# A two-layer streaming encoder: the second layer's first mixer groups are interleaved into the last down projection of the first layer

## What was changed

The last down projection of layer 0 gets a list of twelve steps, one of which is put behind each run of matmuls of an output tile: the small stage B of group 0, stage B of group 1, attention of group 0 and the four folds of the pooling map. While the list runs, the down projection holds PSUM banks 0 to 3, and the steps have the other four. After it, layer 1 starts with stage B of group 2 and attention of group 1.

For this the mixer tiles are laid out anew. Units `kv q pin eg0 brp` come first, with the tables, and are loaded during the last up-projection; `bra eg1 eg2 eg3 out0 out1` lie behind the small tiles and are loaded after the down projection. `sph` has a tile for each layer, both loaded at the start. The order in which up-projection units are loaded behind a mixer changes with the layout, in both layers. In the scheduler's model of transfers one of over 1,000,000 bytes gets 3.5 shares where it had 1 (GpSimd's queue keeps 2).

```diff
-                queues.setdefault(e, []).append([..., 2.0 if e == "pool" else 1.0])
+                queues.setdefault(e, []).append([..., 2.0 if e == "pool" else 3.5 if op.size > 1000000 else 1.0])
...
+        mixw("kv", "q", "pin", "eg0", "brp")
+        expAB = [su("m", f"exp{i}", [128, 8, 128], F32) for i in range(2)]
...
+        mixw("eg1", "eg2", "eg3", "bra", "out0")
+        qT = su("m", "qT", [128, 4, 512], BF16, rows("qT", 4, 1024))
...
+        mixw("out1")
...
-        def ffn_down(l, g, before_batch, extra=None):
+        def ffn_down(l, g, before_batch, extra=None, fill=()):
             NN = g.NN
-            slots = {}
+            slots, fill, held = {}, list(fill), bool(fill)
...
-                bks = [PB.get() for _ in range(4)]
+                bks = [PB.take(b) for b in range(4)] if held else [PB.get() for _ in range(4)]
...
+                        if fill:
+                            for s in fill.pop(0):
+                                s()
-                        if h == 1 and c == 2 and extra is not None:
+                        if h == 1 and c == 0 and extra is not None:
...
-        FFN_AFTER = {0: ["up2"], 1: ["up3"], 2: ["up4"], 3: ["up5"]}
-        MIX_AFTER = {i: [n] for i, (n, _) in enumerate(MIX_UNITS)}
+        FFN_AFTER = {0: ["up2"], 1: ["up5"], 2: ["up6"], 3: ["up3", "up4"]}
+        MIX_EARLY = {3: "kv", 5: "q", 7: "pin", 9: "eg0", 11: "brp"}
+        MIX_LATE = ["bra", "eg1", "eg2", "eg3", "out0", "out1"]
...
+        def begin_1():
+            g0, g1 = mg[1][0:2]
+            main = [lambda: stage_B_small(1, g0), lambda: pool_map(1)] + parts_B(1, g1)
+            att = att_steps(1, g0) + [[lambda g=g: fold_pool(1, g)] for g in range(4)]
+            out = [[prelude_1, main[0]], [main[1], main[2]]]
+            for i, p in enumerate(main[3:]):
+                out.append(att[i] + [p])
+            return out + att[len(main) - 3:]
...
-                stage_B_small(1, gs[0])
-                pool_map(1)
-                folds = [[]] + [[lambda g=g: fold_pool(1, g)] for g in range(4)]
-                stage_B(1, gs[1], att_steps(1, gs[0]))
-                stage_B(1, gs[2], merged(att_steps(1, gs[1]), folds))
+                load_w(1, *MIX_LATE)
+                stage_B(1, gs[2], att_steps(1, gs[1]))
                 i0 = 1
...
-                ffn_down(l, g, before, mix_norm(1, mg[1][2]) if end else None)
+                ffn_down(l, g, before, mix_norm(1, mg[1][2]) if end else None, begin_1() if end else ())
```

More of the change, by code:

```diff
@@ L308, in arrange @@
             if op.kind == "dma":
-                queues.setdefault(e, []).append([free[e] + DMA_START, float(op.size), op, 2.0 if e == "pool" else 1.0])
+                queues.setdefault(e, []).append([free[e] + DMA_START, float(op.size), op, 2.0 if e == "pool" else 3.5 if op.size > 1000000 else 1.0])
             else:
@@ L452, in get, with take @@
         return b
+    def take(self, b):
+        assert b not in self.busy
+        self.busy.add(b)
+        return b
     def pair(self):
@@ L545, in build_nc @@
         ident = sb("ident_s", [128, 128], BF16)
+        sph = [None, sb("sph1", [128, 4, 16], F32)]
         hists = [sb(f"hists{l}", [128, NCH, 2], F32) for l in range(2)]
@@ L567, in build_nc, with mixw @@
         wt = {}
[L568 to L574, removed]
+        sizes = dict(MIX_UNITS)
+        def mixw(*ns):
+            for n in ns:
+                if n == "brp":
+                    rs = [(f"w_brp{g}", g * 2048, (g + 1) * 2048) for g in range(4)]
+                else:
+                    rs = [("w_" + n, 0, sizes[n] * 2)]
+                wt[n] = su("m", "w_" + n, [128, sizes[n]], BF16, rs)
+        mixw("kv", "q", "pin", "eg0", "brp")
+        expAB = [su("m", f"exp{i}", [128, 8, 128], F32) for i in range(2)]
         for n, sz in FFN_UNITS[:11]:
@@ L598, in build_nc @@
         xn = [xn0, xn1]
-        qT = su("m", "qT", [128, 4, 512], BF16, rows("qT", 4, 1024))
         dT1 = su("m", "dT1", [128, 4, 512], BF16, rows("dT1_", 4, 1024))
-        aT = [su("m", f"aT{i}", [128, 4, 512], BF16) for i in range(2)]
         PT = [su("m", f"PT{i}", [128, 2, 1024], BF16, rows(f"PT{i}_", 2, 2048)) for i in range(2)]
-        dT = [su("m", "dT0", [128, 4, 512], BF16, rows("dT0_", 4, 1024)), dT1]
-        kT = [su("m", f"kT{i}", [128, 512], BF16) for i in range(2)]
-        Vw = [su("m", f"Vw{i}", [128, 4, 2, 66], BF16, rows(f"Vw{i}_", 4, 264)) for i in range(2)]
         pinb = [su("m", f"pinb{i}", [128, 528], F32, [(f"pinb{i}h", 0, 64), (f"pinb{i}", 64, 2112)]) for i in range(3)]
         win = [su("m", f"win{i}", [128, 528], F32) for i in range(2)]
+        tg = [[su("m", f"tg{a}{i}", [128, 512], F32) for i in range(2)] for a in range(2)]
+        srt = [over(f"srt{i}", f"tg0{i}", 0, [128, 512], F32, "b", [(f"srt{i}", 0, 2048)]) for i in range(2)]
+        sq = [over(f"sq{i}", f"tg1{i}", 0, [128, 512], BF16, "b", [(f"sq{i}", 0, 1024)]) for i in range(2)]
         atok = [su("m", f"atok{i}", [128, 512], BF16) for i in range(2)]
@@ L611, in build_nc @@
         rden = su("m", "rden", [128, 8], F32)
[L612 to L615, removed]
+        kT = [su("m", f"kT{i}", [128, 512], BF16) for i in range(2)]
+        Vw = [su("m", f"Vw{i}", [128, 4, 2, 66], BF16, rows(f"Vw{i}_", 4, 264)) for i in range(2)]
         wpt = [su("m", f"wpt{l}", [128, 512], BF16) for l in range(2)]
@@ L618, in build_nc @@
         Vcache = su("m", "Vcache", [128, 2, 66], BF16)
-        sph = su("m", "sph", [128, 4, 16], F32)
         kg0 = su("m", "kg0", [128, HALO + TS], BF16)
@@ L622, in build_nc @@
         Vsam = su("m", "Vsam", [128, 2, 66], BF16)
+        sph[0] = su("m", "sph0", [128, 4, 16], F32)
         o32 = su("m", "o32", [128, 128], F32)
@@ L634, in build_nc @@
         resS = su("m", "resS", [128, KT, 18], F32, rows("resS", 4, 144))
-        su("m", "padF", [128, 1952], BF16)
+        mixw("eg1", "eg2", "eg3", "bra", "out0")
+        qT = su("m", "qT", [128, 4, 512], BF16, rows("qT", 4, 1024))
+        aT = [su("m", f"aT{i}", [128, 4, 512], BF16) for i in range(2)]
+        dT = [su("m", "dT0", [128, 4, 512], BF16, rows("dT0_", 4, 1024)), dT1]
+        mixw("out1")
+        su("m", "padF", [128, (END - 8192 - place["m"]) // 2], BF16)
         mixT = su("m", "mixT", [128, KT, 512], BF16, rows("mixT", KT, 1024))
-        xst0 = over("xst0", "padE", 0, [128, KT, HALO + TS], F32, "s", rows("xst0_", 4, 8 * (HALO + TS)))
+        xst0 = over("xst0", "mixT", 8192 - 8 * 4 * (HALO + TS), [128, KT, HALO + TS], F32, "s", rows("xst0_", 4, 8 * (HALO + TS)))
         xst1 = over("xst1", "qT", 0, [128, KT, 512], F32, "s", rows("xst1_", 4, 4096))
@@ L1017, in b_stores, with parts_B, step, ends @@
                 dma(po_o[l], phist[:, :, :], [f"ph{j}" for j in range(4)], [], "misc_out", True)
+        def parts_B(l, G):
+            def step(j):
+                b_pool(l, G, 3 - j)
+                b_query(l, G, j)
+            def ends():
+                qk_flush()
+                b_values(l, G, 2)
+                b_stores(l, G)
+            return [lambda: b_keys(l, G)] + [lambda j=j: step(j) for j in range(4)] + [lambda: b_values(l, G, 0, 2), ends]
         def stage_B(l, G, fill=()):
             fill = list(fill)
-            def filler():
-                if fill:
+            for i, p in enumerate(parts_B(l, G)):
+                p()
+                if i < 5 and fill:
                     for s in fill.pop(0):
                         s()
[L1027 to L1038, removed]
+            for st in fill:
+                for s in st:
+                    s()
         def v_tile(X, xr, c, n, dst, rn, o):
@@ L1070, in stage_B_small @@
             act(pS[:, :, 34:50], src[:, :, 18:34], ACTF.Copy, pr(bk), pn)
-            copy("pool", pS[:, :, 18:34], sph[:, :, :], ["sph"], pn)
+            copy("pool", pS[:, :, 18:34], sph[1][:, :, :], ["sph1"], pn)
             PB.put(bk)
@@ L1427, in ffn_down @@
                     extra.load(2); extra.load(3)
+            assert not fill
             if l == 0:
@@ L1459, in tables, with tables_late @@
         def tables(l, after=()):
-            if l == 1:
-                dma(sph[:], sph_d[l], [], ["sph"], "c5")
             dma(expAB[0][:], expA_d, list(after), ["exp0"], "c2")
             dma(expAB[1][:], expB_d, [], ["exp1"], "c3")
+            if l == 0:
+                tables_late(l)
+        def tables_late(l):
             dma(wraw[l][0], wpt_d[l], [], [wraw[l][1]], "c8")
@@ L1489, in build_nc @@
         dma(invc[:], invc_d, [], ["invc"], "c4", eng="sp")
-        dma(sph[:], sph_d[0], [], ["sph"], "c5", eng="sp")
+        dma(sph[0][:], sph_d[0], [], ["sph0"], "c5", eng="sp")
         dma(wraw[0][0], wpt_d[0], [], [wraw[0][1]], "c8", eng="sp")
         dma(pv[:, PVL:], pvec[:, PVL:], [], ["pv1"], "c0", eng="sp")
+        dma(sph[1][:], sph_d[1], [], ["sph1"], "c5", eng="sp")
         dma(expAB[0][:], expA_d, [], ["exp0"], "c2", eng="sp")
@@ L1531, in build_nc @@
         b_values(0, G0)
```

(29 more changed lines are left out.)

## What the kernel has to compute

```python
for l in range(2):                                   # D = 1024, D_FF = 2816
    xn   = rms_norm(x, norm_mix[l])
    q, k, v, pin, gates = split(xn @ w_in[l])        # 512 | 128 | 128 | 512 | 2048
    a    = sliding_window_attention(rms(q), rms(k), v, sinks[l])   # own 64-frame chunk + 2 before
    pl   = pool_mixer(pin, w_pool[l], pool_scale[l])               # trailing means over 2/4/8/16
    g    = sigmoid(gates + gate_bias[l])
    x    = x + (g[0] * (a @ w_br_attn[l]) + g[1] * (pl @ w_br_pool[l])) @ w_out[l]
    h    = conv3(rms_norm(x, norm_ffn[l]) @ w_up[l])               # causal, depthwise
    gate, val = split(h)
    x    = x + (gelu(gate) * val) @ w_down[l]
```

## Baseline

| What | Value |
|---|---|
| time, median of 3 runs | 3307.49 us (3305.22 to 3328.27) |
| time of the profiled execution | 3305.36 us |
| span of its slowest core | 3303.5 us |
| TensorE matmul busy | 3256.2 us (99%) |
| VectorE / ScalarE / GpSimd busy | 2132.8 / 1567.3 / 1010.8 us |

### Profiler output for the unedited kernel

The page is one execution under the profiler, slowest core; times in us unless marked ns, Lnnn a source line. Parts: engine busy times, 40 slices in busy tenths (PEclk is TensorE's granted clock), DMA queues, the critical chain, the costliest instruction groups (busy, mean ns, idle before and its releaser), DMA issues.

```text
span 3303.5 us, 53818 instructions; the slowest of 8 cores (3294.2 to 3303.5 us)
## 1 busy us (share of the span) xinstructions
PE 3256.2 (99%) x17835; PEld 1598.9 (48%) x17835; DVE 2132.8 (65%) x3379; ACT 1567.3 (47%) x2557; POOL 1010.8 (31%) x1151
## 2 busy tenths in 40 slices
PE   7999999999999999999998999999999999999999
PEld 3644444444444444444444444444455555555554
DVE  5656566657766776668656656565568666686665
ACT  4544444435544464436544444443346544465443
POOL 4322222114432243314442222221233332233211
PEclk8999999999999999999999999999999999999999
DMA  9665554565343234323552222222641122111211
GB/s 200 110 122 115 115 115 103 120 198 171 75 111 85 68 69 111 91 68 81 172 170 33 78 77 77 77 77 105 192 156 41 57 69 69 41 48 51 69 46 46
DMA packets 147617, 320.44 MB, mean 97 GB/s; under 512 B 26352, under 2 KB 85520, under 8 KB 140624
## 3 DMA queue, kind: packets, MB, share of 16 engines
q1 hardware_dynamic: 132896, 211.67, 20.9%
q0 software_dynamic: 6592, 56.79, 11.6%
q10 hardware_dynamic: 7856, 48.53, 4.2%
HBM read 304.18 MB, written 115.41 MB: 127 GB/s over the span
## 4 chain that ended last, share of the span: by engine, by line
PE 95%; DMA 2%; DVE 1%; issue 1%; ACT 1%; POOL 0%; SPq 0%; DVEq 0%; ACTq 0%; POOLq 0%
PE psb L663 93%; PE psb L669 2%; DMA pv<-pvec 1%; DMA xsl<-xT 0%; PE psb L1175 0%; ACT psb L675 0%; DVE PT L678 0%; SPq L688 0%; DMA sph<-sph 0%; ACT srt L675 0%; DVE xn L681 0%; DMA xsl<-x 0%; POOL win L678 0%; ACT pinb L675 0%; POOL sqx L678 0%
## 5 line engine op out<-in xcount | busy, mean ns | idle before, releaser
L663 PE MATMUL psb<-xn,w_up 128*128 128x482 bf16 (+3 forms) x6336 | 1259.2, 362 | 0.0
L663 PEld LDWEIGHTS psb<-xn,w_up 128*128 128x128 bf16 x6336 | 619.9, 98 | 636.0
L678 POOL TENSOR_TENSOR actT<-ug,uv 128x480 bf16<-128x480 f32 (+3 forms) x360 | 425.0, 1180 | 1096.7 <-ACT ug L675 959.0
L681 DVE SCALAR_TENSOR_TENSOR ug<-psb,pv,ug 128x480 f32<-128x480 f32 (+3 forms) x792 | 557.3, 704 | 127.8 <-ACT ug L675 43.4
L663 PE MATMUL psb<-actT,w_dn 128*128 128x480 bf16 (+3 forms) x3168 | 631.3, 361 | 0.0
L681 DVE SCALAR_TENSOR_TENSOR uv<-psb,pv,uv 128x480 f32<-128x480 f32 (+3 forms) x792 | 556.6, 703 | 63.8 <-ACT uv L675 15.1
L675 ACT ACTIVATE ug<-psb,pv 128x480 f32<-128x480 f32 (+3 forms) x396 | 290.8, 734 | 536.1 <-PE psb L663 525.2
L663 PE MATMUL psb<-xn,w_eg 128*128 128x512 bf16 x2048 | 472.0, 380 | 1.4 <-DVE w_brp L685 1.4
L663 PEld LDWEIGHTS psb<-actT,w_dn 128*128 128x128 bf16 x3168 | 310.0, 98 | 315.5
L675 ACT ACTIVATE uv<-psb,pv 128x480 f32<-128x480 f32 (+3 forms) x396 | 292.1, 738 | 179.8 <-PE psb L663 179.5
L675 ACT ACTIVATE tg<-psb,hgb 128x512 f32<-128x512 f32 (+2 forms) x288 | 185.5, 649 | 334.1 <-PE psb L663 326.0
(11 more groups left out here) (169 smaller groups left out, 2564.3 us busy)
## 6 DMA issues: line engine op xcount, KB each, us to landing
wb<-wun POOLq DMA_DIRECT2D x42, 1024.0 KB, 11.5
xsl<-x SPq DMA_DIRECT2D x68, 512.0 KB, 5.7
xm<-xsl SPq DMA_DIRECT2D x64, 512.0 KB, 5.5
xsl<-xT SPq DMA_DIRECT2D x58, 512.0 KB, 6.6
w_up<-wb ACTq DMA_DIRECT2D x22, 1024.0 KB, 5.8
xsl<-xm SPq DMA_DIRECT2D x28, 482.0 KB, 7.8
xsl<-xm SPq DMA_DIRECT2D x28, 480.0 KB, 5.9
x<-xsl SPq DMA_DIRECT2D x28, 480.0 KB, 3.7
```

What stands on the lines that cost most here:

```text
L663: S.op("pe", lambda e: e.matmul(out=out, lhsT=lhsT, rhs=rhs, start=start, stop=stop), reads=reads, writes=writes)
L678: S.op(eng, lambda e: e.tensor_tensor(out=out, in0=a, in1=b, op=op), reads=reads, writes=writes)
L681: S.op("dve", lambda e: e.scalar_tensor_tensor(out=out, in0=a, scalar=s, in1=b, op0=op0, op1=op1), reads=reads, writes=writes)
```

## Measured

The changed kernel took 3298.9 us (median of 14 runs, 3296.9 to 3306.5 us). The forecast was 13 us.

A forecast was written before the change was run, and what follows sets the result against it. The prediction took TensorE to bound the kernel, with some 24 us to be had at the layer turn. Savings of 6.2, 5 and 2 us summed to 13 us, giving 3294 us, range 3284 to 3307.

The forecast's parts named there:

- TensorE bounds the kernel; only the turn can give time back: Whole kernel: TensorE idles 0.9 us in 1400, so only some 24 us at the layer turn are to be had.
- Idle time and lost clock in one core's rows sum to a gain of 13 us: From 1700 to 1800 us: 17.35 us idle and at most 6.8 us of clock, of which 13 us are saved.
- The waits of the first 20 us are saved wholly by the dense down projection: First 20 us of the turn: idle time and lost clock wholly saved, 6.2 us.
- Group 1's attention keeps idling because it lacks the folds between: Second and third windows: only some two fifths, 5 us, of 9.1 us idle and 3.4 us of clock saved.
- The late weights cause little waiting, since only the first is needed soon: Behind the down projection: six units, 35 us of transfer, only the first needed by the first gate tile, some 25 us later.
- The new order elsewhere acts on stretches that are already full: Outside the turn: new order and layout act on stretches already full; no size given.
- The way to the other side: At the turn: four held banks, TensorE's fixed order and late weights cost 20 us, about 3315 us; slower by over 1%: 0.03.

## Looking back

### Why the forecast was too large, point by point

**What made the kernel faster.** The turn from layer 0 to layer 1 (from the first matmul of layer 0's last down projection to the last one of layer 1's group 1 output projection) became 8.4 us shorter in the mean of the cores (179.8 to 171.4 us). The start (up to the first gate matmul) was 2.5 us later in the profiled execution and the rest the same. Two parts of the change shorten the turn, and each does nearly all of it alone: the steps of layer 1 among the down projection's matmuls, and the four folds of the pooling map moved ahead of group 1's attention. The table has the mean turn in us, with the shares and the loads of the changed kernel ("computing steps" are the twelve without their small loads; "behind" leaves some 80 of 264 small matmuls inside, which the scheduler drew there):

| | folds beside group 1's attention | folds ahead of it |
|---|---|---|
| computing steps behind the down projection | 178.5 | 172.2 |
| computing steps inside the down projection | 172.7 | 171.4 |

The interleaving alone takes 5.8 us off, moving the folds of the pooling map ahead of group 1's attention 6.3 us, both 7.1 us; the upper left corner is 1.3 us from the kernel before, inside the scatter, so the new layout and the early loads alone gave nothing that shows. Gaps (time of the turn without a matmul) follow: 16.0, 11.1, 11.1 and 9.6 us. Each entry is one profile, but the repeated runs agree. Over all runs of a kernel the mean span of the eight cores was 3300.3 us before (38 runs) and 3293.1 us after the change (14); with the folds alone put back it was 3293.2 us (7), with the computing steps alone put behind 3294.2 us (6), and with both 3301.8 us (one run; cores 0 to 3 of a second had 3300.6). So the down projection's matmuls are one way to fill these waits, and not the only one.

**A number in the scheduler's model can lose all of it.** With large transfers at one share instead of 3.5, and all else as changed, the turn was 179.7 us: no gain at all. The six weight units that the new layout loads late share the transfer engines with the next group's frames. On core 0 the frames landed 17.7 us after issue, ScalarE had their squares between two exponentials of the attention, and TensorE stood 12.65 us behind that landing (4.6 to 12.6 us on the eight cores, 9.1 us in the mean, against 8.3 us of turn lost). With four of the six units loaded later, the squares as early as before, the frames landed after 6.8 us, ScalarE waited for none, and the turn was 171.0 us. That settles the cause of that loss in the turn. The time did not come back whole: the mean span was 3296.1 us (5 runs) against 3293.1 us.

The traffic fits the number. From 1728 to 1775 us in the changed kernel (core 0) the queue of the weights moved 6.29 MB in 864 packets and that of the frames and results 4.01 MB in 2,176, which is 7.3 and 1.8 KB a packet. While both had work, from 1744 to 1756 us, they moved as many packets each, and the weights four times the bytes (queue 10 is that of the weights, queue 1 that of the frames; packets, MB, share of the transfer engines):

```profile
q10 hardware_dynamic: 468, 3.39, 82.0%
q1 hardware_dynamic: 467, 0.82, 18.5%
```

The Trainium skill, "DMA: Bandwidth & Descriptors", section on queues, rings and completion order, says that each transfer engine takes turns between its queues packet by packet. The trace agrees: 468 packets beside 467, and by their sizes a ratio of 4.1 in bytes, close to the 3.5 shares of the model.

ScalarE's order is the other half: with equal shares an exponential stood 12.6 us behind the squares, which waited for their frames. The same skill, "Perfetto Trace Analysis", on the TensorE instruction, calls ScalarE, VectorE and GpSimd strict first-in-first-out, and the trace agrees.

Step by step of the prediction:

- *TensorE bounds the kernel; only the turn can give time back.* Right: the rest moved by 0.4 us of 3,010.
- *Idle time and lost clock in one core's rows sum to a gain of 13 us, by the prediction's shares some 9 us of idle time and some 4 of clock.* This step failed, by the choice of core and most of all in the clock. On the core whose rows were summed, the turn did fall by 13.9 us, 8.1 of idle time and 5.8 of matmul time, as its granted clock went from 0.97 to 1.00 over 1650 to 1850 us. But that core had the longest turn of the eight in that execution (183.3 us; the mean is 179.8), and its matmul time there was 165.8 us where the mean was 163.0; five of the other cores had 0.98 before, and two have 0.97 after. In the mean of the cores the gaps fell by 7.2 us and the matmul time by 1.2 us. The time is that of the slowest core, and after the change another core is slowest: against the slowest core before, its start is 5.4 us later, its turn 11.6 us shorter, its rest 1.0 us shorter, 7.2 us in sum.
- *The waits of the first 20 us are saved wholly by the dense down projection.* Mis-sized: 2.75 us of gaps stand inside the down projection on that core, nearly all on softmax products (of group 0 and the stream), against 4.35 us idle in those 20 us before.
- *Group 1's attention keeps idling because it lacks the folds between.* Wrong sign. With the folds back beside it, the gaps behind the down projection grew from 7.2 to 8.9 us (turn 172.7 against 171.4, time the same), and with the computing steps behind the down projection the turn grew by 6.3 us: folds do not fill that attention's waits, they take part in them.
- *The late weights cause little waiting, since only the first is needed soon.* Right for the gate tiles: from the first of them to the end of group 1, TensorE idled 0.82 of 70.8 us on the core of the rows. What it left out is that they delay other loads: frames to 17.7 us, where they took 6.8 us with four units moved away, and the 256 KB of the pooling map to 23.43 us when that was loaded among them, which cost one wait of 6.7 to 9.3 us.
- *The new order elsewhere acts on stretches that are already full.* Wrong for the turn, where the order decides 8.3 us (171.4 against 179.7).
- *The way to the other side: starved steps, stalls in the down projection, late gates, 20 us lost.* Not seen: 2.4 us of gaps lie inside the down projection in the mean of the cores, and the gates hardly wait. Its sum does not come out either: 20 us over the 3307.5 us before are 3327 us and not 3315.

**What stays open.** Whether the start is really later. With the same start order the eight-core mean was anything from 109.5 to 113.6 us in eight programs; before it was 108.9, in one profile, whose mean span (3298.6 us) lies 1.7 us under that of the 38 runs, so that part of the 2.5 us may be chance. With layer 1's pooling state loaded late it was 109.9 on four cores, and the mean span 3292.6 us (7 runs) against 3293.1 us, no difference beyond the scatter. The turn with both parts of the change back rests on one profile. How the folds hold up that attention (ScalarE's order, VectorE's, or PSUM banks) was not tried.

### What to carry to other kernels

Sum a forecast over rows of several cores: a stretch on the slowest core is likely to be unusually bad there, and another core will be slowest afterwards. Before work is moved for overlap, try the cheaper rearrangement of the same steps; here either took about 6 us off the turn, and both 7. When loads are made later, look for what else lands in that stretch and which in-order engine waits for it; either the loads are spread, or the consumer is placed behind the true landing time.

### What the runs showed of the hardware that was not expected

A load's time to landing depended on its company far more than on its size: a 1 MB weight unit took 5.8 us in the median of the kernel before and 24.1 us among six issued together, and a 256 KB load took 23.43 us beside them and 7.0 us before. Two queues with work at the same time were served packet for packet (468 and 467 in 12 us), so that the one with packets of 7.3 KB moved four times the bytes of the one with 1.8 KB. The kernel with no interleaving at all, but with those units spread, had the shortest turn (168.9 us) and the lowest ratio (0.9966, with an interval of 0.9951 to 0.9982 that overlaps the changed kernel's).
